# VectorE transposes and two-megabyte weight transfers in the expert loop of a mixture-of-experts encoder block

## The diff under test

Activations and gathered tokens are transposed by VectorE in blocks of 32 x 32, not by TensorE. For that the gathers are made in quarter rows of 1 KB, three indirect DMAs of 128 rows for a block instead of one of 96 rows of 4 KB. The features of a partition are now strided, so each partition's weights are contiguous in HBM: an expert's weights come in six transfers of 2 MB, each 128 runs of 16 KB, where there were eight of 1 MB with runs of 8 KB and four of 1 MB with runs of 4 KB. `norm2_g` is multiplied in once, when the tokens are normalized, instead of into the router's weights and into each block's tokens.

```diff
 # SyncE, in the loop over the blocks (the first block's loads likewise)
-            for k in range(NK):
-                sp.wait_ge(s_used, PE_PER_BLOCK * g - PE_PER_BLOCK + k + 1)
-                sp.dma_start(W1[:, k, :],
-                             w1[bass.ds(e, 1), k * P:(k + 1) * P, :].rearrange("e p n -> (e p) n")
+            for k in range(NK // 2):
+                sp.wait_ge(s_used, PE_PER_BLOCK * g - PE_PER_BLOCK + 2 * k + 2)
+                sp.dma_start(W1[:, 2 * k:2 * k + 2, :],
+                             w1[bass.ds(e, 1), :, :].rearrange("e (p k) n -> (e p) k n", k=NK)[:, 2 * k:2 * k + 2, :]
                              ).then_inc(s_w1[k], 16)
-            for f in range(NF // 2):
-                sp.wait_ge(s_used, PE_PER_BLOCK * g - PE_PER_BLOCK + NK + f + 1)
-                sp.dma_start(W2[:, 2 * f:2 * f + 2, :],
-                             w2[bass.ds(e, 1), 2 * f * P:(2 * f + 2) * P, :].rearrange("e (a p) n -> p (e a) n", p=P)
+            for f in range(2):
+                sp.wait_ge(s_used, PE_PER_BLOCK * g - PE_PER_BLOCK + NK + 2 * f + 2)
+                sp.dma_start(W2[:, 4 * f:4 * f + 4, :],
+                             w2[bass.ds(e, 1), :, :].rearrange("e (p f) n -> (e p) f n", f=NF)[:, 4 * f:4 * f + 4, :]
                              ).then_inc(s_w2[f], 16)
 # TensorE
-            act_transposes(0)
-            x_transposes(16 * g + 32)
...
+            for r in range(NG):
+                pe.wait_ge(s_at, NG * g + r + 1)
+                for f2 in range(NF // 2):
+                    if r == 0 and f2 % 2 == 0:
+                        pe.wait_ge(s_w2[f2 // 2], 16 * g + 16)
+                    m = product(r, f2)
+                    if r == 2:
+                        m.then_inc(s_used, 1)
+                if r == 1:
+                    m.then_inc(s_yf, 1)
 # GpSimd, gather
-            pool.indirect_dma_start(out=XG, out_offset=None, in_=hn_d.ap(),
-                                    in_offset=bass.IndirectOffsetOnAxis(GI, 0),
-                                    bounds_check=last_token, oob_is_err=False).then_inc(s_gath, 16)
+            for r in range(NG):
+                pool.indirect_dma_start(out=XG[:, r, :], out_offset=None, in_=quarters,
+                                        in_offset=bass.IndirectOffsetOnAxis(GI[:, r:r + 1], 0),
+                                        bounds_check=last_row, oob_is_err=False).then_inc(s_gath, 16)
 # ScalarE, in the loop
-            def transposed_act(r):
-                act.wait_ge(s_atp, NG * g + r + 1)
-                act.activation(ATT[:, r, :, :, :].rearrange("p c j t -> p (c j t)"),
-                               bank[r][:, 0:256], ACT.Copy).then_inc(s_at, 1)
 # VectorE, before the loop and in it
-                v.tensor_scalar(HN[:, t, :], X[:, t, :], st4[:, t:t + 1], None, ALU.mult).then_inc(s_xn, 1)
+                v.scalar_tensor_tensor(HN[:, t, :], X[:, t, :], st4[:, t:t + 1], G2,
+                                       ALU.mult, ALU.mult).then_inc(s_xn, 1)
...
-                v.tensor_tensor(XT[:, 4 * q:4 * q + 4, :], four(bank[6 + q]), gain(q), ALU.mult).then_inc(s_xt, 1)
+            for r in range(NG):
+                v.transpose(XT[:, r, :, :], XG[:, r, :].rearrange("p (i k) -> p k i", k=NK)).then_inc(s_xt, 1)
...
                 v.tensor_tensor(ACTV[:, r, :], HB[:, r, 1:512:2], SGM[:, r, :], ALU.mult).then_inc(s_act, 1)
+                v.wait_ge(s_act, NG * g + r + 1)
+                v.transpose(ATT[:, r, :, :], ACTV[:, r, :].rearrange("p (i f) -> p f i", f=NF)).then_inc(s_at, 1)
```

More of the change, by code:

```diff
@@ L244, in encoder_block @@
     T96 = view(fixed, o_av + 1760, 2, COLS, parts=SLOTS)
-    XG = view(fixed, o_qk, D, parts=SLOTS)
-    XT = view(fixed, o_qk + 1024, NK, SLOTS)
+    XG = view(fixed, o_qk, NG, D // NJ)
+    XT = view(fixed, o_qk + 1024, NG, NK, GR)
     HB = view(fixed, o_nt, NG, 2 * FF // NJ)
@@ L250, in encoder_block @@
     ACTV = view(fixed, o_nt + 2304, NG, FF // NJ)
-    ATT = view(fixed, o_gqk, NG, 2, NJ, GR)
+    ATT = view(fixed, o_gqk, NG, NF, GR)
     YN = view(fixed, o_gqk + 768, NG, D // NJ)
@@ L256, in encoder_block @@
     GAT = view(fixed, o_l + NCL + NG * COLS, NG, COLS)
-    TOK = view(fixed, o_l + NCL + 2 * NG * COLS, COLS, parts=SLOTS, dt=I32)
     B1T = view(fixed, o_t, 2 * FF // NJ)
@@ L264, in encoder_block @@
     VT = view(fixed, take(NV), NV)
-    GI = view(fixed, take(1), 1, parts=SLOTS, dt=I32)
+    GI = view(fixed, o_l + NCL + 2 * NG * COLS, NG, dt=I32)
     SI = view(fixed, take(NG), NG, dt=I32)
@@ L284, in encoder_block @@
     JUNK = view(fixed, o_a, D)
+    G2 = view(fixed, o_a, D)
     ident = CF[:, CI:CI + P]
@@ L341, in encoder_block @@
     s_dt, s_ons, s_onc, s_gm = sem("choices_ready"), sem("slot_onehot_ready"), sem("column_onehot_ready"), sem("gates_by_expert_ready")
-    s_rw2 = sem("router_scaled")
     s_exg, s_exr = sem("top_logits_ready"), sem("top_exp_ready")
@@ L346, in encoder_block @@
     s_emap = sem("expert_map_ready")
-    s_w1 = [sem(f"w1_slot{k}_loaded") for k in range(NK)]
-    s_w2 = [sem(f"w2_slot{k}_loaded") for k in range(NF // 2)]
+    s_w1 = [sem(f"w1_pair{k}_loaded") for k in range(NK // 2)]
+    s_w2 = [sem(f"w2_half{k}_loaded") for k in range(2)]
     s_used = sem("weight_slot_used")
     s_idx, s_gath, s_yst = sem("indices_copied"), sem("tokens_gathered"), sem("y_added")
-    s_xtp, s_xt = sem("x_transposed"), sem("xt_ready")
+    s_xt = sem("xt_ready")
+    s_g2 = sem("norm2_row_loaded")
     s_b1 = sem("b1_loaded")
@@ L355, in encoder_block @@
     s_gi, s_gc = sem("glu_input_ready"), sem("gates_copied")
-    s_atp, s_at = sem("act_transposed"), sem("act_t_ready")
+    s_at = sem("act_t_ready")
     s_yf, s_yn = sem("y_full"), sem("y_ready")
@@ L387, in first_w1 @@
             for k in slots:
-                sp.dma_start(W1[:, k, :], w1[0, k * P:(k + 1) * P, :]).then_inc(s_w1[k], 16)
-        first_w1((0, 1, 6, 7))
+                sp.dma_start(W1[:, 2 * k:2 * k + 2, :],
+                             w1[0].rearrange("(p k) n -> p k n", k=NK)[:, 2 * k:2 * k + 2, :]).then_inc(s_w1[k], 16)
+        first_w1((0, 3))
         wait_full(sp, ("pt", 3, NT - 1))
@@ L395, in _ @@
         wait_full(sp, ("pv", NP - 1))
-        first_w1((2, 3, 4, 5))
+        first_w1((1, 2))
         wait_empty(sp, ("s", HA - 1, NT - 1))
@@ L402, in _ @@
         wait_full(sp, ("wo", NT - 1, 1))
-        for f in range(NF // 2):
-            sp.dma_start(W2[:, 2 * f:2 * f + 2, :],
-                         w2[0, 2 * f * P:(2 * f + 2) * P, :].rearrange("(a p) n -> p a n", p=P)).then_inc(s_w2[f], 16)
+        for f in range(2):
+            sp.dma_start(W2[:, 4 * f:4 * f + 4, :],
+                         w2[0].rearrange("(p f) n -> p f n", f=NF)[:, 4 * f:4 * f + 4, :]).then_inc(s_w2[f], 16)
         sp.wait_ge(s_emap, 1)
@@ L627, in _ @@
                 u = t - 2
-                pe.wait_ge(s_rw2, 1)
+                pe.wait_ge(s_rw, 48)
                 wait_empty(pe, ("hT", u, 0), ("hT", u, 1))
@@ L675, in _ @@
         assert done[0] == len(jobs)
[L678 to L686, removed]
         def hidden(r, k):
             for j in range(NJ):
-                m = pe.matmul(bank[r][GR * j:GR * (j + 1), :], XT[:, k, GR * r:GR * (r + 1)],
+                m = pe.matmul(bank[r][GR * j:GR * (j + 1), :], XT[:, r, k, :],
                               W1[:, k, 512 * j:512 * (j + 1)], start=k == 0, stop=k == NK - 1)
@@ L699, in product @@
                     m = pe.matmul(bank[3 + r // 2][GR * j:GR * (j + 1), 256 * (r % 2):256 * (r % 2 + 1)],
-                                  ATT[:, r, c, f2, :], W2[:, 2 * f2 + c, 256 * j:256 * (j + 1)],
+                                  ATT[:, r, 2 * f2 + c, :], W2[:, 2 * f2 + c, 256 * j:256 * (j + 1)],
                                   start=f2 == 0 and c == 0 and r != 1, stop=f2 == NF // 2 - 1 and c == 1,
@@ L705, in _ @@
         wait_empty(pe, ("rep",), ("gmT",))
-        x_transposes(16)
         blocks = pe.value_load(EMAP[0:1, MAXB:MAXB + 1], min_val=E, max_val=MAXB)
         with pe.Fori(0, blocks) as g:
-            pe.wait_ge(s_xt, 2 * g + 2)
+            pe.wait_ge(s_xt, NG * g + NG)
             for k in range(NK - LATE):
-                pe.wait_ge(s_w1[k], 16 * g + 16)
+                if k % 2 == 0:
+                    pe.wait_ge(s_w1[k // 2], 16 * g + 16)
                 for r in range(NG):
@@ L714, in _ @@
                 m.then_inc(s_used, 1)
-            for k in range(NK - LATE, NK):
-                pe.wait_ge(s_w1[k], 16 * g + 16)
+            pe.wait_ge(s_w1[NK // 2 - 1], 16 * g + 16)
             for r in range(NG):
@@ L724, in _ @@
                     m.then_inc(s_hf, 1)
[L726 to L731, removed]
-            act_transposes(0)
-            x_transposes(16 * g + 32)
[L736 to L752, removed]
+            for r in range(NG):
[8 more added lines that the diff above has]
+                    m.then_inc(s_yf, 1)
         nb = pe.value_load(EMAP[0:1, MAXB:MAXB + 1], min_val=E, max_val=MAXB)
```

(46 more changed lines are left out.)

## The computation

```python
n2 = rmsnorm(x, norm2_g)                       # 512 x 1024
logits = n2 @ router_w + router_b              # 32 experts
topv, topi = top_k(logits, 4); gates = softmax(topv)
for each expert e, for the tokens that chose e:
    hh  = n2[tokens] @ w1[e] + b1[e]           # 1024 -> 2048, 8 MB of weights
    glu = min(hh[..., ::2], 7); lin = clip(hh[..., 1::2], -7, 7)
    act = glu * sigmoid(1.702 * glu) * (lin + 1)
    x[tokens] += gate * (act @ w2[e] + b2[e])  # 1024 -> 1024, 4 MB of weights
out = rmsnorm(x, final_g)
```

## Baseline

| | |
|---|---|
| median of 3 runs | 1527.27 us (1527.02 to 1527.79) |
| span of the profiled execution, all times of the profile | 1525.0 us |
| TensorE busy | 1451.5 us (95%) |
| VectorE, ScalarE, GpSimd busy | 412.5, 280.7, 244.5 us (27%, 18%, 16%) |
| matmuls of `hidden` (L691), busy | 669.6 us |
| matmuls of `product` (L699), busy | 351.4 us |
| transposes of the activation (L730), busy | 42.0 us |
| chain that ended last: TensorE, DMA | 84%, 8% of the span |
| of it, waiting for `arena<-in_w` (weights) | 7% of the span |
| DMA, the whole span | 452.72 MB, 297 GB/s |

### Its profile

How to read it: one execution, slowest core, us unless ns; L and a number is a source line. 1 busy time by engine, 2 the same in 40 slices (tenths; PEclk the granted TensorE clock), 3 DMA queues, 4 the chain that set the end, 5 groups by cost and what they waited for, 6 DMA issues and landing times.

```text
span 1525.0 us, 33907 instructions
## 1 busy us (share of the span) xinstructions
PE 1451.5 (95%) x14155; PEld 644.4 (42%) x14155; DVE 412.5 (27%) x988; ACT 280.7 (18%) x545; POOL 244.5 (16%) x342
## 2 busy tenths in 40 slices
PE   6999989799589999999999999999999999999995
PEld 3344447444534433334443334444333444443332
DVE  1008152622432222223222223222222322222233
ACT  3413022431101111111111111111111111111112
POOL 0000000000002221112122111223111222221111
PEclk9999995799689999999999999999999999999997
DMA  9110000260559999999999999999999999999983
GB/s 359 45 49 0 0 25 25 83 261 0 221 190 364 384 388 394 399 394 398 391 388 388 397 399 400 396 386 392 390 396 394 400 398 378 393 387 392 388 324 118
DMA packets 103864, 452.72 MB, mean 297 GB/s; under 512 B 16543, under 2 KB 25175, under 8 KB 71076
## 3 DMA queue, kind: packets, MB, share of 16 engines
q1 hardware_dynamic: 82232, 426.54, 70.5%
q0 software_dynamic: 17728, 16.86, 5.5%
q10 hardware_dynamic: 3884, 9.04, 1.6%
HBM read 442.63 MB, written 18.91 MB: 303 GB/s over the span
## 4 chain that ended last, share of the span: by engine, by line
PE 84%; DMA 8%; DVE 5%; ACT 1%; issue 1%; POOL 0%; SPq 0%; DVEq 0%; POOLq 0%
PE bank L691 40%; PE bank L699 19%; DMA arena<-in_w 7%; PE bank L483 6%; PE bank L476 5%; PE bank L623 4%; PE bank L730 2%; PE bank L684 1%; PE bank L569 1%; PE bank L576 1%; PE bank L604 1%; DVE fixed L1085 1%; PE bank L632 1%; ACT fixed L902 1%; DVE arena L1120 1%
## 5 line engine op out<-in xcount | busy, mean ns | idle before, releaser
L691 PE MATMUL bank<-arena,fixed 128*32 128x512 f32 x6144 | 669.6, 594 | 3.8 <-DMA arena<-in_w 2.8
L691 PEld LDWEIGHTS bank<-arena,fixed 128*32 128x32 f32 x6144 | 202.9, 110 | 451.0 <-issue 445.7
L699 PE MATMUL bank<-arena,fixed 128*32 128x256 f32 x6144 | 351.4, 381 | 0.0
L1303 DVE TENSOR_TENSOR fixed<-bank,fixed 128x512 f32<-128x512 f32 x96 | 66.4, 692 | 788.0 <-PE bank L691 788.0
L699 PEld LDWEIGHTS bank<-arena,fixed 128*32 128x32 f32 x6144 | 189.7, 110 | 129.9 <-issue 10.7
L823 POOL DMA_INDIRECT sum_d<-fixed x96 | 150.5, 1568 | 15.1 <-issue 14.2
L976 ACT ACTIVATE fixed<-fixed 128x256 f32<-128x256 f32 x96 | 43.2, 450 | 560.6 <-DVE fixed L1304 560.6
L799 POOL COPY fixed<-fixed 96x1 int32 (+1 forms) x34 | 6.1, 179 | 635.2 <-PE bank L684 614.5
L786 POOL TENSOR_TENSOR fixed<-fixed 128x1 f32<-128x1 f32 x130 | 63.3, 487 | 205.5 <-ACT fixed L997 202.6
L483 PE MATMUL bank<-arena,fixed 128*128 128x512 f32 x192 | 85.7, 609 | 0.0
L476 PE MATMUL bank<-fixed,arena 128*128 128x512 f32 x192 | 82.8, 592 | 0.8 <-DVE fixed L1045 0.8
(11 more groups left out here) (191 smaller groups left out, 807.3 us busy)
## 6 DMA issues: line engine op xcount, KB each, us to landing
arena<-in_w SPq DMA_DIRECT2D x384, 1024.0 KB, 16.9
arena<-in_w_in SPq DMA_DIRECT2D x6, 2048.0 KB, 16.1
arena<-in_w_out SPq DMA_DIRECT2D x1, 4096.0 KB, 21.6
fixed<-rel_d ACTq DMA_DIRECT2D x8, 448.0 KB, 3.7
fixed<-in_x SPq DMA_DIRECT2D x4, 512.0 KB, 6.3
hn_d<-fixed ACTq DMA_DIRECT2D x1, 2048.0 KB, 7.0
sum_d<-fixed ACTq DMA_DIRECT2D x1, 2048.0 KB, 13.2
fixed<-sum_d SPq DMA_DIRECT2D x4, 512.0 KB, 5.1
```

The costliest lines, as they stand in the source:

```text
L691: m = pe.matmul(bank[r][GR * j:GR * (j + 1), :], XT[:, k, GR * r:GR * (r + 1)], W1[:, k, 512 * j:512 * (j + 1)], start=k == 0, stop=k == N ...
L699: m = pe.matmul(bank[3 + r // 2][GR * j:GR * (j + 1), 256 * (r % 2):256 * (r % 2 + 1)], ATT[:, r, c, f2, :], W2[:, 2 * f2 + c, 256 * j:256 ...
L1303: step(v.tensor_tensor(z, bank[r][:, :], B1T, ALU.add))
```

## Expected

The prediction took TensorE (33.14 us a block) and DMA (33.3 us, slightly slower) as both full. A balance of 0.7 us a block, 22 us in all, less some 3 us ahead of the loop, gave 1507 us, between 1474 and 1532.

## Measured

Change in run time: -3.2%.

The changed kernel takes 1477.92 us (median of 4 runs, 1476.08 to 1479.65) against 1527.42 us: a ratio of 0.9675, 95% interval 0.9661 to 0.9688, or 49.5 us less. The profiled execution took 1476.08 us, its span is 1474.0 us.

The account below looks back on a forecast made before the run.

Parts of the forecast that it names:

- TensorE and DMA are both full, and TensorE's gain alone becomes waiting: Expert loop: transposes off TensorE take 2.14 us from a block's 33.14; most of that gain becomes waiting for weights.
- The forecast's 33.3 us for DMA: Expert loop: DMA's time for a block's 12.58 MB of weights and 0.53 MB of gathers and sums at 394 GB/s.
- Longer runs and half as many transfers save 1.0 to 1.2 us a block: Weight loads in the expert loop: fewer packets and half as many transfers save DMA 1.0 to 1.2 us a block.
- The rates that the forecast took for longer runs: Weight slices ahead of the loop move 406 to 427 GB/s; a block's weights would take 29.5 us at 427.
- The quarter rows make more small packets and cost 0.4 us a block: Gather in the expert loop: quarter rows make more small, dear packets, an estimated 0.4 us of DMA a block.
- a DMA gain of 0.7 us a block: Expert loop: balance of the savings on weights and the gather's added cost, 22 us in all.
- 3 us lost ahead of the loop: Ahead of the expert loop: three gathers and a slower normalization cost some 3 us.
- VectorE has room for its transposes: Expert loop: VectorE, 27% busy, can take the transposes, which lie under the other groups' products.

## Afterwards

### Why the direction was right and the size wrong

**The main cause.** In the expert loop DMA sets the time, and the change made DMA 1.8 us a block faster, 33.8 to 32.03 us. Two causes share it. The larger was not in the forecast at all: the gathered tokens now land evenly on all 128 partitions of the buffer. With the old gather put back alone, the kernel took 1509.1 us instead of 1477.9. The partitions are the reason, not the length of the rows: full rows of 4 KB in three gathers took 1515.8 us on 32 partitions side by side and 1472.8 us on every fourth partition, with nothing else changed. The second cause is the longer runs of the weights: with the twelve transfers of 4 and 8 KB runs put back alone it was 1500.5 us.

**TensorE and DMA are both full, and TensorE's gain alone becomes waiting.** Right. TensorE's part of a block fell from 33.14 to 30.96 us, 2.18 us where 2.14 were forecast, and with that alone, the gather and the transfers of before put back, the kernel took 1529.7 us, no gain (ratio 1.0007, 0.9998 to 1.0017). An estimated 8 us of that at most were lost to TensorE's clock, which fell to 0.82 to 0.84 over parts of seven blocks; the rest of TensorE's gain, 2.18 us in each of 32 blocks, went into waiting for weights, at 33.84 us a block. TensorE's gain is still a condition: the new transfers in the kernel before, with TensorE at 33.14 us a block, gave only 5 us (1522.4). The forecast's 33.3 us for DMA was too low: it came from 394 GB/s in a stretch in which TensorE set the pace, and where DMA was waited for a block took 33.8.

**Longer runs and half as many transfers save 1.0 to 1.2 us a block.** The mechanism was right for the runs, the size a little high: 0.74 us, 32.77 to 32.03. Half as many transfers saved nothing: with six large transfers of 4 and 8 KB runs the kernel took 1502.7 us, against 1500.5 with twelve. The rates that the forecast took for longer runs (406 to 427 GB/s ahead of the loop) were of the old, shorter runs, and slices of 383 and 394 lie among them; they could not show what longer runs give, so that the size came out near is in part luck.

**The quarter rows make more small packets and cost 0.4 us a block.** This is the step that failed, in sign. The gather's new form saved 1.05 us a block with the weights' transfers unchanged (33.8 to 32.8 us). It was priced by the number and size of packets. The trace has only 1,088 packets more in that queue, 32 a gather, as many as the completions of two more DMAs, and nearly the same data packets (2,004 of 4 KB and 72 smaller ones, against 2,048); and what a gather costs is not its own packets alone but also what it does to the weights being written at the same time. The records of single packets in the traces show both, from 900 to 1360 us of four kernels, all with the weights in 16 KB runs (mean ns of a packet; "beside" are packets of weights during which one of a gather was under way):

```
kernel                                     gather,   weights, 16 KB,     weights,
                                           4 KB      beside a gather     the others
changed                                    161       647                 618
full rows, every fourth partition          159       640                 618
full rows, one gather on 96 partitions     199       774                 618
full rows, 3 x 32 partitions side by side  220       787                 618
```

Where rows are bunched, both the gather's packets and those of the weights beside them take longer, and no others. Over all of a block's 768 packets of weights the mean is 641 ns with one gather on 96 partitions and 622 in the changed kernel. Spread evenly over 16 engines, that is an estimated 0.92 us a block, and the gather's own packets add 0.15, of the 1.27 us (33.30 against 32.03) that the old gather costs the changed kernel. With 64 of 96 slots filled on average (2,048 token-expert pairs in 32 blocks), one gather of 96 puts its rows mostly on partitions 0 to 63.

The Trainium skill, in "SBUF — State Buffer", section "Door 1: The DMA port swizzle", says that a transfer's pace depends on how many of 16 ports its partitions reach, and that partitions 0 to 63 reach only eight, no more than 0 to 31. The runs agree in order: on 32 and on 96 partitions slow, on every fourth of 128 fast. An estimate by that page's map: 64 rows are 256 KB, 32 KB a port on eight ports instead of 16 KB on sixteen; 16 KB of weights take one engine a median of 611 ns in these traces, so 0.6 us a block. The runs lost 1.05 and 1.27 us; about half of the loss is not explained by that count. No run shows the ports themselves.

**The sum.** The forecast was a DMA gain of 0.7 us a block (1.1 less 0.4), 22 us in all, and 3 us lost ahead of the loop, which adds up to 1508 us where 1507 was forecast; measured are 0.74 for the runs and 1.05 for the gather, 1.8 us a block. From the first block to the last, the matmuls of `hidden` start 33.39 us apart on average before (1035.1 us over 31 blocks) and 31.67 us after (981.9 us), which is 53 us; the loop starts 1.5 us later (3 had been forecast), and the end takes 0.8 us more. That leaves 51 us, the difference of the two spans.

**VectorE has room for its transposes.** Right: a transpose of 128x256 takes 0.655 us for the activations and 0.614 us for the tokens, VectorE went from 27% to 33% busy, and all idle time of TensorE just before its `product` matmuls, 16.0 us, is put down to weights. TensorE waited for the transposed tokens once, 8.2 us, ahead of the first block.

### What to carry to other kernels

Here weights streamed at the full rate of the DMA engines, and the gather beside them was paid for in their pace, and not only by its bytes. In a kernel like this, look at the partitions on which such a transfer lands, and try small gathers spread over all 128 (1515.8 against 1472.8 us here). When two engines are both near the limit, price each saving twice, alone and with the other's limit moved: TensorE's 2.2 us a block were worth nothing alone and the new transfers 5 us, while the whole gave 49.5 us. (The new gather was not run in the kernel before.) And take DMA's pace from blocks in which it is really waited for (33.8 us here), not from a mean over blocks that TensorE limits.

### What the runs showed of the hardware that had not been expected

Two kernels that differ only in the slice to which an indirect DMA writes, 32 partitions side by side or every fourth of 128, differ by 43 us (1515.8 and 1472.8 us) for about 8 MB of gathered rows beside 400 MB of weights. A packet of 16 KB of weights takes 787 ns beside the gather in the first and 640 in the second, and 618 in both where no gather is under way.

An indirect gather of 1 KB rows onto 128 partitions shows in the trace mostly as packets of 4 KB, nearly as many as for whole rows (2,004 against 2,048).

The price of a run of weights is about 9 ns of one DMA engine: 9.25 by the pace (2048, 1536 and 768 runs a block at 32.77, 32.50 and 32.03 us), 8.3 by the packets' own medians (159, 309 and 611 ns for 4, 8 and 16 KB). Whether the weights come in six or in twelve transfers makes no difference beyond some 2 us in 1500.
